# Moving gate buffers and constant loads in a two-sequence encoder block

### Which function is being tuned?

```python
h = rmsnorm(x, attn_norm)
dq, dk, dv, cq, ckv, kr, ga, gb = split(h @ w_in)
out_a = diff_attention(rope(dq), rope(dk), dv) @ w_o_diff
q, kv = rmsnorm(cq, q_norm) @ w_uq, rmsnorm(ckv, kv_norm) @ w_ukv
out_b = mla_attention(q, kv, rope(kr)) @ w_o_mla
merged = sigmoid(ga + b0) * out_a + sigmoid(gb + b1) * out_b
x = x + merged @ w_out
h = rmsnorm(x, ffn_norm);  x = x + (silu(h @ w_g) * (h @ w_u)) @ w_d
h = rmsnorm(x, ple_norm);  x = x + (p @ w_ple) * sigmoid(h @ w_pg + b)
return rmsnorm(x, final_norm)
```

### Which lines change?

`mc` moves to bytes that held the second value buffer of the attention, so that `xsD` and `gbcE` no longer overlap it; SyncE waits for the first projection of the gate stage instead of for the last `mgT` write before it loads them. `lgb` and the sixth x buffer change offsets. The three loads of `lgb` and `tkr` become a function, which the second sequence's data calls from the last stage of the first sequence, after the transposes of its last normed tile.

```diff
         xsA = [at("xsA%d" % i, R0 + o, [128, D], F32)
-               for i, o in enumerate((88064, 92160, 96256, 100352, 115712, 119808))]
+               for i, o in enumerate((88064, 92160, 96256, 100352, 115712, 137472))]
-        lgb = at("lgb", R0 + 126976, [128, 640], F32)
+        lgb = at("lgb", R0 + 119808, [128, 640], F32)
...
-        mc = [[at("mc%d%d" % (k, i), Z + 32768 + 2048 * (4 * i + k), [128, 512], F32) for k in range(4)]
+        mc = [[at("mc%d%d" % (k, i), R0 + 144384 + 2048 * (4 * i + k), [128, 512], F32) for k in range(4)]
...
+            def load_latent_consts():
+                e.dma_start(out=lgb[:, 0:384], in_=qn_d.partition_broadcast(128)).then_inc(d_lgb, 16)
+                e.dma_start(out=lgb[:, 384:640], in_=kvn_d.partition_broadcast(128)).then_inc(d_lgb, 16)
+                e.dma_start(out=tkr[:], in_=tabt_d).then_inc(d_lgb, 16)
...
-                e.dma_start(out=lgb[:, 0:384], in_=qn_d.partition_broadcast(128)).then_inc(d_lgb, 16)
-                e.dma_start(out=lgb[:, 384:640], in_=kvn_d.partition_broadcast(128)).then_inc(d_lgb, 16)
-                e.dma_start(out=tkr[:], in_=tabt_d).then_inc(d_lgb, 16)
                 if s == 0:
+                    load_latent_consts()
                     load_consts()
...
-                e.wait_ge(c_mg, 32 * (s + 1))
+                filled(("c", s, 0, 0, 0))
                 e.dma_start(out=gbcE[:], in_=g_ffn_d.partition_broadcast(128)).then_inc(d_gbc, 16)
                 for t in range(NT):
                     if t >= 2:
                         gone(("d", s, t - 2, 1))
                     e.dma_start(out=xsD[t % 2][:], in_=x_d[s, t * 128:(t + 1) * 128, :]).then_inc(d_xsD[t % 2], 16)
...
                     for t in range(4):
                         load_x(s + 1, t)
+                    filled(("nG", s, NT - 1))
+                    load_latent_consts()
```

### Where does the old version spend its time?

One profiled execution on the slowest core, in us unless ns is written; L12 is line 12 of the kernel. 1 busy time (PEld: TensorE's weight loads), 2 busy tenths in 40 slices (PEclk: granted clock), 3 DMA queues, 4 the chain that ended last, 5 costly groups with the idle time before them and its releaser, 6 DMA issues.

```text
span 3093.5 us, 58539 instructions; the slowest of 8 cores (3080.0 to 3093.5 us)
## 1 busy us (share of the span) xinstructions
PE 2868.8 (93%) x20944; PEld 1597.7 (52%) x20944; DVE 1325.8 (43%) x2381; ACT 1286.3 (42%) x1753; POOL 573.3 (19%) x946
## 2 busy tenths in 40 slices
PE   4889989889999999999968999898899999999998
PEld 3445545555444448448443555455554444584583
DVE  4755435554335221222766553444543362212237
ACT  3255567886223210221452555688842231102124
POOL 4510011121101110111356000112211011001113
PEclk9999999999999999999989999999999999999999
DMA  8232321121334774665464223212013357746632
GB/s 175 76 78 56 71 27 29 29 41 13 36 40 130 96 99 66 80 81 79 134 149 104 68 49 61 40 29 38 18 13 37 52 140 91 100 60 79 94 54 109
DMA packets 262457, 218.25 MB, mean 71 GB/s; under 512 B 65570, under 2 KB 235554, under 8 KB 262180
## 3 DMA queue, kind: packets, MB, share of 16 engines
q0 software_dynamic: 230240, 113.00, 29.2%
q1 hardware_dynamic: 31940, 101.52, 10.4%
HBM read 290.77 MB, written 33.55 MB: 105 GB/s over the span
## 4 chain that ended last, share of the span: by engine, by line
PE 79%; DVE 8%; issue 4%; ACT 4%; DMA 3%; POOL 1%; SPq 0%; DVEq 0%; ACTq 0%; POOLq 0%
PE ps L470 58%; PE ps L712 7%; PE ps L687 4%; PE ps L637 3%; ACT pt L953 2%; PE ps L659 2%; PE ps L592 1%; PE ps L535 1%; DMA wslot<-w_ukv_v 1%; PE ps L458 1%; PE ps L514 1%; ACT pt L951 1%; DVE odf L1239 1%; DVE onm L1225 1%; DVE onm L1241 1%
## 5 line engine op out<-in xcount | busy, mean ns | idle before, releaser
L470 PE MATMUL ps<-h2T,wslot 128*128 128x512 bf16 x2816 | 612.7, 379 | 0.0
L953 ACT ACTIVATE pt<-ps 128x1024 bf16<-128x1024 f32 (+1 forms) x576 | 528.2, 980 | 118.3 <-PE ps L687 117.3
L470 PEld LDWEIGHTS ps<-h2T,wslot 128*128 128x128 bf16 x2816 | 274.4, 98 | 325.2
L470 PE MATMUL ps<-hT,wslot 128*128 128x512 bf16 x1792 | 413.5, 379 | 4.4 <-DVE QT L1151 3.8
L951 ACT ACTIVATE pt<-ps 128x1024 bf16<-128x1024 f32 (+1 forms) x320 | 275.8, 894 | 227.1 <-PE ps L637 178.1
L995 ACT ACTIVATE sg<-ps 128x512 f32<-128x512 f32 x176 | 105.1, 597 | 634.8 <-PE ps L470 634.8
L712 PE MATMUL ps<-V,pt 128*128 128x129 bf16 x4352 | 331.6, 224 | 5.9 <-POOL pt L1544 4.9
L470 PE MATMUL ps<-wslot,hid 128*128 128x256 bf16 x2816 | 309.7, 273 | 0.0
L712 PEld LDWEIGHTS ps<-V,pt 128*128 128x128 bf16 x4352 | 253.9, 99 | 102.3 <-issue 95.8
L1307 DVE TENSOR_TENSOR hid<-ps,sg 128x512 bf16<-128x512 f32 x176 | 121.6, 691 | 419.5 <-PE ps L470 419.5
L470 PEld LDWEIGHTS ps<-wslot,hid 128*128 128x128 bf16 x2816 | 275.1, 98 | 32.5
(11 more groups left out here) (155 smaller groups left out, 3367.3 us busy)
## 6 DMA issues: line engine op xcount, KB each, us to landing
wslot<-w_ffn_gate POOLq DMA_DIRECT2D x44, 512.0 KB, 5.8
wslot<-w_ffn_up POOLq DMA_DIRECT2D x44, 512.0 KB, 7.6
wslot<-w_ffn_down POOLq DMA_DIRECT2D x16, 1408.0 KB, 11.6
xsA<-x SPq DMA_DIRECT2D x32, 512.0 KB, 10.0
xsD<-x SPq DMA_DIRECT2D x32, 512.0 KB, 3.5
y<-ys SPq DMA_DIRECT2D x32, 512.0 KB, 2.6
scr<-stg SPq DMA_DIRECT2D x24, 512.0 KB, 2.8
rtab<-rope_tabs SPq DMA_DIRECT2D x32, 256.0 KB, 3.9
```

The costliest lines, as they stand in the source:

```text
L470: ins = e.matmul(out, lhsT=lh, rhs=rh, start=i == 0, stop=i == n - 1)
L953: e.activation(out=p[:].rearrange("p (m q) -> p m q", m=2)[:, :, 0:w], in_=pair(r).rearrange("p (m q) -> p m q", m=2)[:, :, 0:w], func=AF.Exp,
```

### How long did it take before?

| what | value |
|---|---|
| timed runs | 3094.84 and 3443.39 us, median 3269.11 us |
| profiled execution, own time | 3095.11 us |
| its span, slowest core | 3093.5 us (all cores 3080.0 to 3093.5 us) |
| TensorE busy | 2868.8 us, 93% |
| VectorE busy | 1325.8 us, 43% |
| ScalarE busy | 1286.3 us, 42% |
| TensorE in the chain that ended last | 79% |
| granted TensorE clock of the cores | 0.982 to 0.985 |

### Faster or slower?

New time over old: 0.9929, so faster.

| what | before | after |
|---|---|---|
| median of all timed runs | 3097.33 us (10) | 3078.11 us (11) |
| ratio of the undisturbed runs | 1 | 0.9929, 95% interval 0.9917 to 0.9941 |
| profiled execution, slowest core's span | 3093.5 us | 3069.1 us |
| TensorE busy, slowest core | 2868.8 us | 2864.7 us |

In some executions of every kernel here, over 3160 us in the case of these two, the cores of one die, sometimes of both, show a lower clock; the ratios, and the medians over the cores further down, leave those executions or dies out. The ratio means 22.0 us less (0.0071 of 3097.33), between 18.3 and 25.7 us. TensorE's work is the same; its idle time shrank.

What follows compares the result with a forecast made beforehand. TensorE was taken to bound the kernel, busy 93% of the span. Savings of 8.8, 8.0 and up to 10.8 us made 27.6, less 2 and 3 held back: about 22.6 us, giving 3072.5 us, range 3062 to 3090.

Steps and rivals of the forecast that it cites:

- The wait for the first normed tile in the output projection: Output projection, both sequences: TensorE's waits of 6.21 and 5.37 us vanish once x is loaded before the stage.
- The lower clock after each wait: After TensorE's waits: the next 16 matmuls lose 2.2 us and the transposes 0.4 us; estimated alike at the second sequence's start.
- The awaited load in the output projection: Start of the output projection: VectorE idles 9.97 us for the first x tile, issued only after the last gate write.
- A late third x tile: Output projection: still loaded only when the first buffer is free, beside feed-forward weights; may leave 1 us in each sequence.
- The start of the second sequence: Early rotary table removes TensorE's 8.20 us wait; with clock loss up to 10.8 us, less 3 us held back.
- The clock term: Second sequence's start: a clock loss after the wait, estimated like the output projection's, 2.2 us plus 0.4 us.
- The other term: Second sequence's start: 3 us held back because the seventh x tile may be awaited, DMA engines being 93% busy.
- The strongest way to the other side: Late x tiles at the second sequence's start and delayed y stores cost all the gain and 10 us more, 3105 us.
- the larger traffic of the gate stage: Gate stage: two x tiles and a vector are added to its transfers, and nothing waits for them.

### Why was the prediction right, and which of its terms were wrong?

The change is 0.71% faster (interval 0.59 to 0.83%), 22.0 us of 3097.33, to 3078.11 us by the medians of all timed runs; 22.6 us were forecast, from 3095.11 down to 3072.5 us, in a range of 3062 to 3090. The cause is that TensorE stood idle at three places for loads issued too late, and that these loads now start earlier: each place is shorter in the trace (8.15, 7.6 and 7.75 us, medians of eight cores), and each part of the change, made alone, shortened its own places and left the others. The parts also add up: averaged over all eight cores, the spans fell by 14.8 us with the output-projection part alone (gate buffers moved, that stage's x tiles and norm vector loaded early) and by 7.2 us with the constants' part alone (norm vectors and rotary table of the second sequence loaded in the last stage).

- *The wait for the first normed tile in the output projection goes whole.* It does. The forecast took off 6.21 and 5.37 us, the idle times ahead of these transposes. They now start 6.2 and 5.4 us earlier after the stage's first matmul (16.51 to 10.35 us, 15.72 to 10.33 us).
- *The lower clock after each wait costs 2.2 us, and 0.4 us for slower transposes.* Right in kind; the interval that holds it shrank by 2.2 and 2.1 us. With the loads left late and TensorE kept multiplying during the wait, the start of the transposes moved by less than 0.3 us, and the same interval still shrank by 1.8 and 2.0 us. So the clock has a price apart from the wait, somewhat under the 2.6 us forecast; the stages as a whole shrank by 1.5 us each. The Trainium skill, page "TensorE: Matmul & The Clock Gate", section "What's actually happening", has a gate that drops the array from 2.4 to 1.2 GHz when it has been idle; the granted clock and the durations here agree (0.50 behind the 6.84 us gap at the end of the last stage, where a 512-column matmul takes 0.63 us, against 0.38 us once the clock is back at 1.00).
- *The awaited load in the output projection is the first x tile.* Only partly. With the norm vector alone put back behind the last gate write and the x tiles early, the two stages grew again by 2.25 and 3.65 us of the 8.15 and 7.75. The trace of before names the x tile, which landed last; the vector, issued beside it, landed at 942.4 us, 8.7 us after the stage's first matmul, where the change reads it 7.8 us after. With the x tile early, it would have been late as well.
- *A late third x tile leaves 1 us in each sequence.* Too large for the change as traced. VectorE still waits 1.70 us for it, but the intervals that could show it are 4.14 and 4.23 us where later ones are 3.9 us (11.7 for three), so 0.2 and 0.3 us reach TensorE. That the two stages gave 15.9 us where 14.8 were forecast (8.8 and 8.0 less 2) is the sum of this and of a clock term that was too large. The risk was real, though: with the output-projection part alone, one of four cores waited 4.08 us on VectorE for this tile in the second sequence, and its stage took 109.5 us where the others took 105.4 to 106.3.
- *The start of the second sequence gives 8.2 us of wait and 2.6 us of clock, less 3 us for x tiles that are now awaited: 7.8 us.* The sum was near (7.6 us measured) by luck: its terms were wrong and cancel. The fourth x tile's transposes moved from 21.1 to 13.6 us after the first, 7.5 us. The clock term was too large: with the loads late and TensorE kept multiplying through that wait, the fifth tile's transposes followed after 3.8 instead of 5.5 us, and the stage became 1.4 us shorter, not 2.6. The other term failed in its mechanism: no x tile is awaited at all. What takes its place is two things. Before, the tiles behind the long wait followed each other by 4.0, 4.2 and 4.0 us, later ones by 4.5 and 4.2 in turn, so part of the delay was being made up; in the change they come at 4.6, 4.5 and 4.2 us, and a gain of 8.6 us at the fifth tile is 7.6 at the end of the stage. And there is a new wait, for the latent value weights, 0.6 to 1.8 us on four of the eight cores, where no core had it before; the wait for the rotary table had covered it. These four cores take 83.9 to 84.5 us for the stage, the other four 82.1 to 82.7.
- *The strongest way to the other side, late x tiles and y stores held up by the table's load.* It did not come: the last stage takes 81.9 us with and without the early load, and no x tile is awaited behind it. Nor did anything wait for the larger traffic of the gate stage, 189.6 us in both kernels.

The timings alone would not have settled this: for the output-projection part alone the ratio was 0.9964 (0.9948 to 0.998), for the constants' part alone 0.9985 (0.9972 to 0.9997). Together they give about 16 of the 22 us, with intervals wide enough for all. The metric takes the slowest of eight cores, and which core that is varies; the mean over the cores gives 14.8 and 7.2, or 22.1 us. One thing stays open: the kernel with its waits filled has stages 4.4 us shorter in the trace, and its time shows nothing of it (1.0006, interval 0.9987 to 1.0024). The trace is of its fastest execution, and averaged over the cores 2.3 us are there once one execution of 3111.34 us is set aside; the rest is unexplained.

### What carries over to other kernels?

Read from the trace not only how long the critical engine waits but which of its neighbours in the queue would have been awaited next: here the named load was the last of several late ones, and moving it alone gained 5.9 and 4.1 us where all together gained 8.15 and 7.75. Add the low clock behind a gap to the price of a wait, but less than the slower rows at its end suggest: forecast at 2.6 us, it was worth 1.7 to 2.0 us to the next tile in three places and 1.4 to 1.55 us to the stage. Where the time is that of the slowest of several cores, look at the mean over the cores too: it showed two parts adding up that the time alone did not. And a buffer's place can decide when a load may start: here eight gate buffers moved by 29 KB let the norm vector's load start at 741.4 instead of 935.28 us, and neither the gate stage nor the last stage grew for it.

### What did the runs show of the hardware?

With the constants' early loads alone, a 256 KB weight load that GpSimd issued among 512 KB x tiles issued by SyncE landed 13.8 us after its issue on one core and 19.5 us on another in the same execution, at a DMA share of 0.86 to 1.17. The first core had it 3.6 us before it was read; the other waited 3.53 us. The Trainium skill, page "DMA: Bandwidth & Descriptors", section "Issuing engines are not separate DMA queues", says that transfers from all issuing engines run on the same 16 DMA engines and interleave. These landings fit that, but no run here separates it from other causes of a late landing.
